# A twelfth weight slot, norm weights loaded late, decay rows in bf16 parts, and shorter chains around the norm and the router

## What was changed

- A twelfth slot (`area(8)`) takes unit 91. For this the arena is laid out anew: `oT` moves to 16, `goT` to 0, v_new to `xy` and into `r`, `pick` gets a tensor of its own, y_e, pos and gate lie in the mask tables, and the order of slots in each layer is changed. In layer 0 unit 5 now waits for the last transpose of q and k and unit 6 for the last attention output; in layer 1 unit 0 is loaded after the last solve.
- The norm vectors are loaded later: those behind the experts when 29 experts have used w1.
- The row of log decays is written as three bf16 parts on partitions 0, 32 and 64 (first, middle, rest), and one bf16 product over 80 partitions broadcasts their sum.
- v is turned three steps behind the projection, not two.
- The gather of tokens is signalled when `pick` is done, the transposes of the gated picks wait for a semaphore of their own; in the router `pos` is computed ahead of the gates, and the fourth residual product moves behind the ranks.
- The Newton step of the reciprocal root runs on ScalarE.

```diff
-MOE_SLOTS = ((0, 1, 2, 3, 8, 7, 4, 5, 6), (4, 5, 0, 1, 6, 2, 3, 7, 8))
-HELD = {93: SLOTS, 90: SLOTS + 1}
+MOE_SLOTS = ((0, 1, 2, 3, 8, 6, 7, 4, 5), (8, 4, 5, 6, 7, 0, 1, 2, 3))
+HELD = {93: SLOTS, 90: SLOTS + 1, 91: SLOTS + 2}
+LN_AT = 3
...
-        spare += [held[:], xy[:].rearrange("p (j n) -> p j n", j=DJ)]
+        spare += [held[:], xy[:].rearrange("p (j n) -> p j n", j=DJ), area(8, [DJ, HALF])]
...
+                sp.wait_ge(x_ready, 4 * layer + 2)
+                load_unit(layer, 91)
                 sp.wait_ge(lgT_ps, NT * (layer + 1))
-                sp.wait_ge(x_ready, 4 * layer + 2)
                 load_unit(layer, 90)
...
                 if u < 4:
                     sp.wait_ge(proj_ps, 2 * (u + 2) + 2)
                 elif u == 5:
+                    sp.wait_ge(tr_ps, 8)
+                elif u == 6:
                     sp.wait_ge(o_ps, HEADS)
...
+                        sp.wait_ge(s3_ps, GROUPS)
+                        load_unit(1, 0)
                         sp.wait_ge(og_ps, 2 * GROUPS)
...
             def free_for_moe1(u):
-                if u < 2:
+                if u < 3:
                     sp.wait_ge(og_ps, 2 * GROUPS)
-                elif u < 4:
-                    sp.wait_ge(mid_ps, u - 1)
-                elif u == 4:
+                elif u < 5:
                     sp.wait_ge(gt_ps, 2 * GROUPS)
-                elif u < 8:
+                elif u < 7:
+                    sp.wait_ge(mid_ps, u - 4)
+                else:
                     sp.wait_ge(mix_ps, 12)
-                else:
-                    sp.wait_ge(x_ready, 6)
...
             pool.wait_ge(x_ready, 2)
-            load_ln(1, a["ffn_ln_g"][0], a["ffn_ln_b"][0])
...
+            pool.wait_ge(fast[0].w1_used, 29)
+            load_ln(1, a["ffn_ln_g"][0], a["ffn_ln_b"][0])
...
-            pool.wait_ge(x_ready, 6)
+            pool.wait_ge(fast[1].w1_used, NE + 29)
             load_ln(3, a["ffn_ln_g"][1], a["ffn_ln_b"][1])
...
-                        mm(bank, ident[0:VH, h:h + 1].to_broadcast([VH, P]),
-                           g_row[0:VH].rearrange("p x c -> p (x c)"), start=True, stop=False)
+                        mm(bank, head_bf[0:G_ROWS, h:h + 1].to_broadcast([G_ROWS, P]),
+                           g_row[0:G_ROWS].rearrange("p x c -> p (x c)"), start=True, stop=False)
                         last = mm(bank, mask_bf[:], ident_bf[:].rearrange("p x c -> p (x c)"), start=False, stop=True)
...
-                    if n >= 10:
-                        v_tokens(n - 2)
-                v_tokens(14)
+                    if n >= 11:
+                        v_tokens(n - 3)
                 for i in range(4):
-                    if i == 1:
-                        v_tokens(15)
+                    if i == 0:
+                        v_tokens(13)
                     z_block(i)
+                    if i < 2:
+                        v_tokens(14 + i)
...
+                    own.link(do(w, var, ACT.Ln))
+                    own.link(do(r, w, ACT.Exp, scale=-0.5))
+                    own.link(do(w, r, ACT.Square))
+                    own.link(do(w, w, ACT.Identity, scale=half, bias=eps[:, 1:2]))
+                    do(r, r, ACT.Copy, scale=w).then_inc(rstd_sb, 1)
...
                     dve.wait_ge(rstd_sb, 2 * n + t + 1)
-
-                    own.link(v.tensor_tensor(out=w, in0=r, in1=r, op=ALU.mult))
-                    own.link(v.tensor_tensor(out=w, in0=w, in1=var, op=ALU.mult))
-                    own.link(v.tensor_scalar(out=w, in0=w, scalar1=-0.5, scalar2=1.5, op0=ALU.mult, op1=ALU.add))
-                    own.link(v.tensor_tensor(out=r, in0=r, in1=w, op=ALU.mult))
-                    v.scalar_tensor_tensor(out=x[:, t], in0=y[:, t], scalar=r, in1=shift, op0=ALU.mult,
+                    v.scalar_tensor_tensor(out=x[:, t], in0=y[:, t], scalar=spread[:, t, 1:2], in1=shift, op0=ALU.mult,
                                            op1=ALU.add).then_inc(x_ready, 1)
...
+                    if n == 2:
+                        own(v.memset(g_row[0:G_ROWS].rearrange("p x c -> p (x c)"), 0.0))
+                    if n == 3:
...
+                        v.tensor_copy(first, row).then_inc(gr_sb, 1)
+                        dve.wait_ge(gr_sb, 1)
+                        own.link(v.tensor_tensor(out=g_rest[0:VH], in0=row, in1=first, op=ALU.subtract))
+                        own.link(v.tensor_copy(g_mid[0:VH], g_rest[0:VH]))
+                        v.tensor_copy(mid, g_mid[0:VH]).then_inc(gr_sb, 1)
+                        v.tensor_tensor(out=last, in0=g_rest[0:VH], in1=g_mid[0:VH], op=ALU.subtract).then_inc(gr_sb, 1)
```

More of the change, by code:

```diff
@@ L47 @@
 GROUPS = VH // 4
+G_ROWS = 2 * 32 + VH
 SOLVE_BANKS = (2, 3, 6, 7)
@@ L97, in conv_block, with slot_more @@
     return 2 * n + i + (8 if n < 4 else -8 if n < 8 else 0)
-MOE_SLOTS = ((0, 1, 2, 3, 8, 7, 4, 5, 6), (4, 5, 0, 1, 6, 2, 3, 7, 8))
-HELD = {93: SLOTS, 90: SLOTS + 1}
+MOE_SLOTS = ((0, 1, 2, 3, 8, 6, 7, 4, 5), (8, 4, 5, 6, 7, 0, 1, 2, 3))
+HELD = {93: SLOTS, 90: SLOTS + 1, 91: SLOTS + 2}
+LN_AT = 3
+def slot_more(layer, u):
+    slot = u % SLOTS
+    return HELD[91] if slot == MOE_SLOTS[layer][LN_AT] else slot
 def slot_moe(layer, u):
@@ L252, in build, with in_slot @@
         xeT = area(0, [DJ, CAP])
-        pick = area(1, [GROUP, NT, CAP])
-        gpick = area(2, [GROUP, NT, TILES, CAP])
-        gpT = area(5, [GROUP, NT, P])
+        pick = sb("pick", [P, GROUP, NT, CAP])[:]
+        gpick = area(1, [GROUP, NT, TILES, CAP])
+        gpT = area(4, [GROUP, NT, P])
+        lgT = area(4, [NT, P])
+        xe = area(7, [2, P])
+        route_at = 2 * 256
         eh, hm = (sb(f"gated{i}", [P, FH])[:] for i in range(2))
         hT = sb("hT", [P, TILES, CAP])[:]
[L258 to L263, removed]
+        gates = k("mask_b")
+        y_e = gates[:, 64:64 + Q]
+        pos = gates[:, 64 + Q:].rearrange("p (t e) -> p t e", t=NT)
+        gate = k("mask_a")[:, 0:NT * NE].rearrange("p (t e) -> p t e", t=NT)
+        pos_more, gate_more = (xy[:, i * NT * (NIT - NE):(i + 1) * NT * (NIT - NE)].rearrange("p (t e) -> p t e", t=NT)
+                               for i in range(2))
         spare = [area(24 + 16 * i, [DJ, HALF]) for i in range(SLOTS - RING)]
-        spare += [held[:], xy[:].rearrange("p (j n) -> p j n", j=DJ)]
+        spare += [held[:], xy[:].rearrange("p (j n) -> p j n", j=DJ), area(8, [DJ, HALF])]
         def slot_tile(i):
             return ring[:, i] if i < RING else spare[i - RING]
+        def in_slot(slot):
+            return slot_tile(slot).rearrange("p j n -> p (j n)")[:, 0:2 * D].rearrange("p (a d) -> p a d", a=2)
+        lnp = (area(8, [2, D]), in_slot(MOE_SLOTS[0][LN_AT]), area(16, [2, D]), in_slot(MOE_SLOTS[1][LN_AT]))
         def scratch(shape, dt=F32):
@@ L297, in build @@
         ba_T = area(28, [SEQ])
-        g_row = area(30, [3, P])
+        g_rest = area(29, [SEQ])
+        g_mid = area(30, [SEQ], BF16, 2)
+        g_row = area(30.5, [3, P], BF16, 2)
         xc = area(32, [2, 2, TAPS - 1 + SEQ])
@@ L385, in __init__ @@
                 (self.pick,
+                 self.gpick,
                  self.gathered,
+                 self.gpT_ps,
                  self.xe,
@@ L403, in moe_sems @@
         def moe_sems(name):
-            return [sem(f"{name}_{s}") for s in ("pick", "gathered", "xe", "gpt", "w1_used", "h_ps", "sig", "hm", "hT_ps",
+            return [sem(f"{name}_{s}") for s in ("pick", "gpick", "gathered", "gpT_ps", "xe", "gpt", "w1_used", "h_ps", "sig", "hm", "hT_ps",
                                                  "hT", "y_ps", "y", "own", "scattered")]
@@ L490, in load_expert @@
                                 sp.wait_ge((s.w1_used, s.h_ps, s.y_ps)[m], n + (s.e + 1 - DEPTH))
-                            sp.dma_start(part(m, 3 * c + m), src).then_inc(more_full[layer][2 * c + m // 2], 16)
+                            sp.dma_start(part(m, slot_more(layer, 3 * c + m)), src).then_inc(more_full[layer][2 * c + m // 2], 16)
                     for n in range(DEPTH):
@@ L766, in router, with residual @@
                 last.then_inc(lg_ps, 1)
-                for h in range(TILES):
+                def residual(h):
                     mm(psum[h][:], k("alpha"), x[:, :, h * Q:(h + 1) * Q], start=True, stop=False)
+                for h in range(3):
+                    residual(h)
                 pe.wait_ge(a_sb, layer + 1)
@@ L784, in gather @@
                     for h in range(TILES):
-                        mm(psum[4][h * CAP:(h + 1) * CAP, 0:Q].rearrange("p (c q) -> p c q", c=2), pick[:, b, t],
+                        last = mm(psum[4][h * CAP:(h + 1) * CAP, 0:Q].rearrange("p (c q) -> p c q", c=2), pick[:, b, t],
                            by_j[:, h::TILES], start=(t == 0), stop=(t == NT - 1), tile_position=(0, h * CAP))
+                last.then_inc(s.gathered, 1)
+                pe.wait_ge(s.gpick, wait + s.e)
                 for t in range(NT):
@@ L789, in gather @@
```

(74 more changed lines are left out.)

58 lines of the change are left out of this document (31 added, 27 removed).

## The computation

```
for layer in range(2):
    mix = attention_mixer(x, ...) if layer == 0 else gdn_mixer(x, ...)
    x = layer_norm(ALPHA * x + mix, mix_ln_g[layer], mix_ln_b[layer])
    ffn = moe_ffn(x, router_w, router_bias, w1[layer], w3[layer], w2[layer])
    x = layer_norm(ALPHA * x + ffn, ffn_ln_g[layer], ffn_ln_b[layer])

# moe_ffn: scores = sigmoid(x @ router_w); best of 4 groups, two experts in it
#   hb = silu(xb @ w1[e]) * (xb @ w3[e]);  y = hb @ w2[e], times the gate
# gdn_mixer: q, k, v = silu(causal_dwconv(x @ w_in)), q and k normalized
#   gc = cumsum(g);  decay = exp(gc_i - gc_j) where i >= j
#   a = I + strict(beta k k^T * decay), solved for v and k;  attn = q k^T * decay
#   o = (q e^gc) state + attn v_new, normalized, times silu(z), @ w_out
```

## Baseline

| | |
|---|---|
| time, median of 3 | 1413.79 us |
| the profiled execution's own time | 1413.0 us |
| its span | 1411.2 us |
| TensorE busy | 1158.4 us (82%) |
| TensorE weight loads busy | 728.1 us (52%) |
| VectorE busy | 399.5 us (28%) |
| ScalarE busy | 224.1 us (16%) |
| moved by DMA | 461.21 MB, mean 327 GB/s |

### Its profile

One profiled execution on the slowest core, in us unless ns is written; L12 is line 12 of the kernel. 1 busy time (PEld: TensorE's weight loads), 2 busy tenths in 40 slices (PEclk: granted clock), 3 DMA queues, 4 the chain that ended last, 5 costly groups with the idle time before them and its releaser, 6 DMA issues. The chain is left out here.

```text
span 1411.2 us, 34086 instructions
## 1 busy us (share of the span) xinstructions
PE 1158.4 (82%) x14947; PEld 728.1 (52%) x14947; DVE 399.5 (28%) x1126; ACT 224.1 (16%) x589; POOL 14.4 (1%) x28
## 2 busy tenths in 40 slices
PE   8898889867677677869999899988988777677685
PEld 4444456544444444548778458444555444444443
DVE  1344512111111111134358753133111111111114
ACT  0123111100000000114432114101110001000011
POOL 0000100000000000010000000000000000000000
PEclk9999899999999999989999999999999999999998
DMA  9931699999999999955133332649999999999995
GB/s 361 380 120 60 268 393 428 426 424 429 424 427 428 424 427 426 424 222 179 62 118 120 120 128 83 254 197 423 426 424 427 428 424 427 426 427 426 425 427 212
DMA packets 63140, 461.21 MB, mean 327 GB/s; under 512 B 3824, under 2 KB 4000, under 8 KB 30320
## 3 DMA queue, kind: packets, MB, share of 16 engines
q1 hardware_dynamic: 61680, 455.92, 78.7%
q0 software_dynamic: 1408, 4.56, 0.9%
HBM read 459.41 MB, written 1.05 MB: 326 GB/s over the span
## 5 line engine op out<-in xcount | busy, mean ns | idle before, releaser
L825 PE MATMUL bank<-ring,arena 128*32 128x128 f32 x5888 | 204.9, 294 | 125.0 <-DMA ring<-in_moe_w 102.8
L825 PEld LDWEIGHTS bank<-ring,arena 128*32 128x32 f32 x5888 | 178.6, 115 | 147.4 <-DMA ring<-in_moe_w 91.7
L1157 ACT ACTIVATE arena<-bank 128x256 f32<-128x256 f32 (+4 forms) x184 | 78.0, 426 | 360.3 <-PE bank L788 146.4
L1651 DVE SCALAR_TENSOR_TENSOR gated<-gated,bank 128x128 f32<-128x128 f32 x64 | 18.4, 288 | 412.0 <-ACT gated L1231 412.0
L785 PE MATMUL bank<-x,arena 128*32 128x256 f32 x1024 | 130.8, 637 | 4.3 <-DVEq L1612 4.3
L825 PE MATMUL bank<-arena 128*32 128x128 f32 x2048 | 76.5, 306 | 59.3 <-DMA arena<-in_moe_w 59.2
L928 PE MATMUL bank<-xy,ring 128*128 128x256 f32 x512 | 115.8, 384 | 0.0
L928 PEld LDWEIGHTS bank<-xy,ring 128*128 128x128 f32 x512 | 97.1, 193 | 13.5 <-issue 0.8
L825 PEld LDWEIGHTS bank<-arena 128*32 128x32 f32 x2048 | 65.7, 120 | 66.8 <-DMA arena<-in_moe_w 65.6
L1231 ACT ACTIVATE gated<-bank 128x128 f32<-128x128 f32 x64 | 17.7, 277 | 450.5 <-PE bank L825 450.5
L806 PE MATMUL bank<-arena 32*128 32x256 f32 x1056 | 84.0, 432 | 4.0 <-issue 2.8
(11 more groups left out here) (231 smaller groups left out, 1020.0 us busy)
## 6 DMA issues: line engine op xcount, KB each, us to landing
ring<-in_moe_w SPq DMA_DIRECT2D x125, 2048.0 KB, 40.7
arena<-in_moe_w SPq DMA_DIRECT2D x63, 2048.0 KB, 40.0
ring<-in_gdn_w_in SPq DMA_DIRECT2D x12, 2048.0 KB, 9.1
ring<-in_ab_w_in SPq DMA_DIRECT2D x5, 2048.0 KB, 22.7
ring<-in_gdn_w_out SPq DMA_DIRECT2D x4, 2048.0 KB, 8.5
held<-in_moe_w SPq DMA_DIRECT2D x2, 2048.0 KB, 16.9
ring<-in_ab_w_out SPq DMA_DIRECT2D x2, 2048.0 KB, 25.9
xy<-in_moe_w SPq DMA_DIRECT2D x2, 2048.0 KB, 20.7
```

The source lines that it names most:

```text
L825: last = mm(psum[5][h * CAP:(h + 1) * CAP, m * FH:(m + 1) * FH], xeT[:, j], slot_tile(slots[m])[:, j, h // 2 * SEQ + h % 2:(h // 2 + 1) * ...
L1157: return do(o, i, ACT.Copy, **kw)
```

## Forecast, written ahead of the run

TensorE was taken to bound the gated delta stage and the weight stream to pace the expert stages. 1413.8 - 9.2 (decay rows) - 3 (v) - 3 (norms) - 3 (experts) = 1395.6; predicted 1395.5 us, between 1388 and 1404.

## On the chip

The kernel now needs 1.3% less time.

The changed kernel takes 1394.94 us (median of 4 executions, 1391.91 to 1399.66) against 1413.82 before: ratio 0.9869, 95% interval 0.9841 to 0.9897, so 18.9 us less. The profiled execution is the slowest of the four, 1399.66 us with a span of 1397.9 us. The executions of the changed kernel lie 8 us apart, those of the kernel before 0.8 us in the same session (3 and 4 us in two later ones); differences of 2 or 3 us are therefore read from stages in the traces too.

A forecast was written before the change was run, and what follows sets the result against it.

The forecast's parts named there:

- the two largest terms: Gated delta stage: 9.2 us less TensorE work on decay-row broadcasts, and 3 us of a 4.9 us wait for silu filled.
- Decay rows: Gated delta stage: float32 broadcasts cost 14.7 us of TensorE, bf16 products of the same columns 5.5; 9.2 us less.
- Later turn of v: Gated delta stage: turning v a step later fills a 4.9 us wait for VectorE's silu; counted as 3 us.
- VectorE is busy there too, so I count 3: Gated delta stage: of the 4.9 us wait for silu only 3 us counted as gain, VectorE being busy there.
- Norms: Newton step hides under ScalarE's gain pass, so each of the two norms behind the experts ends 1.5 us earlier: 3 us.
- Experts: Both expert stages: one slot less at the second layer's start, shorter waits at the end, start offset by norm vectors; together 3 us.
- one slot less behind the second layer's mixer norm: Second layer, mixer norm to first expert: stream already full, one slot less to load, less a gap, gives about 1.5 us.
- the waits at the end: End of expert stages: almost TensorE's own work ends the stage, so only waits of about 1 us per layer go.
- an earlier start offset by the norm vectors: Experts start 1 to 2 us earlier by shorter norm and router chain; 1 MB norm vectors in the stream, 2.5 us, give it back.
- The way to a slower kernel: Later v holds silu's buffers, about 2 us in six steps; late norm vectors cost 2.5 us per layer; 1417 us, slower chance 0.03.

## Looking back

### Why the prediction was right, and where its steps missed

The forecast was 1395.5 us, and 1394.94 was measured. The mechanism of the two largest terms, TensorE's work and its wait in the gated delta stage, was right, but that the sum came within 0.6 us is luck: two terms were too large and one too small.

**The main cause.** The kernel became faster because TensorE, which has hardly a gap in the gated delta stage (9.4 us of waits in 310 us before), has less to do and to wait for there. With the bf16 decay rows and the later turn of v added alone to the kernel before, it took 1400.09 us against 1414.31, so 14.2 us of the 18.9 come from these two. With the Newton step of the norm's reciprocal root on ScalarE alone it took 1410.31 us, 4.0 us less. Together that is 18.2. The new weight slot and layout, the shorter router chain and the late norm vectors leave 0.7 us as a whole, well inside the interval of the 18.9 (14.6 to 22.5 us). The vectors cost about 2.7 us of it (below), so the others may bring about as much; the router chain and the layout weren't tried apart.

**Decay rows: counted 9.2 us, by the difference of two busy sums (14.7 and 5.5).** Oversized by two, and a sum of two parts that the prediction didn't see. By starts, a pair of heads' rows and masks took 2.12 us and takes 0.66, 11.7 us over 8 pairs: the busy sums count the overlap of neighbouring records, which is larger for the bf16 ones. And a wait of ScalarE's making came up, 5.3 us against 0.6, since ScalarE reaches the first decays behind a tanh and two table loads of 1.28 us each, which the slow rows had hidden. 11.7 - 4.7 = 7.0, and the timeline from the first row to the block behind the last pair is 6.9 us shorter (55.9 to 49.0). With the float32 rows put back in the changed kernel that stretch took 55.9 us again, and the time rose by 9.4 us (1404.36); the remaining 2.4 us are within the spread of the executions. The Trainium skill ("FP8 and Floating Point Precision", section "TensorE Precision Notes") has four passes for true float32. By that, and as an estimate, a row of 384 columns in float32 would hold TensorE four times as long as in bf16; the starts show 0.84 us against 0.165, five times, and the trace decides.

**Later turn of v: counted 3 us of a 4.9 us wait.** Undersized. With the turn put back two steps behind, the time rose by 5.2 us (1400.17). The 4.9 us wait for silu came back, and the work behind it ran 1.5 us slower at a granted clock of 0.50, while 1.8 us of waiting for VectorE elsewhere went. In the kernel before the same wait cost still more: the four transposes and the block of z's projection behind it took 1.11 and 9.47 us, where 0.60 and 7.03 are usual, so 3.0 us on top (start us, us, operation, wait ahead of it):

```profile
780.53 1.11 PE L984 MATMUL bank<-const,arena 128*128 128x128 f32 x4 [4.86 <-DVE arena L1717]
781.44 9.47 PE L998 MATMUL bank<-ring,xy 128*128 128x512 f32 x16
```

The step "VectorE is busy there too, so I count 3" held in its sign, as VectorE took back 1.8 us; what it left out is that a wait of this length also slowed the work behind it.

**Norms: 1.5 us at each of the two behind the experts.** Right: 11.04 to 9.62 us and 11.12 to 9.63 us.

**Experts: counted 3 us, 1.5 from one slot less behind the second layer's mixer norm, about 1 per layer from the waits at the end, an earlier start offset by the norm vectors.** This step failed. From before to after the experts went from 449.3 to 449.5 us and from 448.5 to 447.4, 1 us in all. Over all traces, both layers together took 896.9 to 897.9 us in the three kernels with the old layout and 894.6 to 897.0 in the four with the new one and the norm vectors at expert 29. With eleven units held in place of twelve the kernel took 1394.67 us, no longer than with twelve. The half that was right is the tail: from w3 of expert 29 on TensorE needs 28.4 us (28.8 before, where one product still waited 0.52 us for its weights), the stream is through before that, and a unit less at the end shortens nothing. What was missed is that the slot less at the start isn't a gain either: the stream then runs dry and waits for the first expert (its share falls to 0.75 in the 10 us that start 12.7 us behind the mixer norm, where it was 1.02). With eleven units held it falls further, to 0.54 at the same distance, and the stage is no longer for it. That the late norm vectors cost about 2.5 us was right in kind: loaded two experts later, when TensorE waits for no more weights, the experts took 445.9 and 445.0 us and the whole 1392.22 us, 2.7 less, though the intervals of the two ratios overlap. The earlier start was there too, but small: from the end of the mixer norm to the first gating by VectorE 20.3 us against 21.6 in layer 0 and 20.4 against 21.1 in layer 1, less than the late load takes.

The way to a slower kernel that the prediction named, silu held up by the later turn, didn't come about: TensorE's only new wait for VectorE is the 1.8 us. Its 1417 us doesn't follow from its own terms either: 2 us in each of six steps and 2.5 us in each layer, on top of the forecast sum of 1395.6, make 1412.6.

### What to carry to other kernels

Price a shortened operation by the distance between starts of what stands before and behind it, not by the difference of busy sums, and then ask which engine hands over the buffers that it now asks for sooner; here that was ScalarE, with two table loads in front of the work. More room for prefetched weights pays only if the consumer would have waited for them: count TensorE's own work behind the last wait before giving memory to a slot. And a small late transfer on another queue still took its time from the full stream here, so put it behind the last unit that anyone waits for.

### What was not expected of the hardware

A long wait on TensorE cost more than its length. After 4.87 us without work the same four transposes of v took 1.11 us, not 0.60, and a block of z's projection 7.98, not 7.03, at a granted clock of 0.50 for the first 3 us. After the wait of 1.8 us the next such block took its usual 7.03. The lower clock behind the expert norm also makes the same stage longer in one trace than in another: in the changed kernel the granted clock was at 0.50 until 631.8 us, and in the kernel with eleven units, the same program in this stage, it rose at 623.8.

```profile
626.00:630.00 4.00, 3.13 (x20) 1.69 (x20) 0.69 (x1) 0.38 (x1) 2.24 (x1) 0.50 0.02 4
630.00:634.00 4.00, 4.00 (x16) 3.39 (x15) 0.00 (x0) 0.00 (x0) 0.00 (x0) 0.77 0.00 0
```

```profile
622.00:626.00 4.00, 3.12 (x29) 2.59 (x27) 0.72 (x2) 1.79 (x3) 3.86 (x5) 0.77 0.03 8
626.00:630.00 4.00, 4.00 (x25) 3.40 (x19) 0.00 (x0) 0.38 (x1) 0.74 (x1) 1.00 0.01 4
```

The first fence is the changed kernel (window, length, PE, PEld, DVE, ACT, POOL busy, granted clock, DMA share, GB/s), the second the kernel with eleven units, whose norm ends 1.5 us earlier (622.0 against 623.5). In the first the clock is at its lower level (0.50, 1.2 GHz) for all of 626 to 630 and rises 8.3 us behind the norm's end; in the second it is at the upper (1.00, 2.4 GHz) by then and had risen 1.8 us behind the norm's end. Before the rise TensorE had worked since 622.4 us in the first, but for 0.9 us of waiting, and since 620.9 in the second. The stages then took 313.8 and 311.2 us. In the kernel with the norm vectors two experts later, again the same program in this stage, the clock rose 8.0 us behind the norm and the stage took 313.7 us.

The first projection also differs between traces, but there the clock isn't shown as the cause. Its 64 records took 29.87 us in the changed kernel's trace and 27.82 in that with eleven units; in the first, the products up to 14 us took 1.0 to 1.2 us, not 0.59, while the profile gives a granted clock of 1.00 in both. Why the clock rises at another moment is left open; that the changed kernel's executions spread over 8 us may come from it and wasn't tried.
